# A two-layer decoder trunk: first weight chunk multiplied in f32, loads and splits at the head of each layer reordered, layer loop unrolled

## The diff under test

- The layer loop is written out, so that counts in waits are constants.
- Chunk 0 (q) is no longer split: x is kept transposed in f32 as well (`x_f32`), and q is a f32 product, in two halves of K, the first after the first half of the chunk has landed. `split_done` and `hi_done` count 23 chunks a layer.
- Only the identity and x are loaded ahead of chunks 0 to 2; the small parameters, the other constants, positions and the router's follow behind chunks 2, 4, 8 and 10. Chunk 3 waits until TensorE has used chunk 0.
- TensorE's order is q, k, a, z, v, where it was a, z, q, k, v. High halves of 1 and 2 stand ahead of the decay, that of 3 behind the copies of z; the low halves of 1 and 2 ahead of the split of w_a, that of 3 ahead of the scan.
- The rope tables are made between the r tiles and the ks copies of layer 0 on ScalarE, and behind the k tiles on VectorE.

```diff
@@ sync
-            sp.dma_start(cst[:, :], constants).then_inc(tables_landed, 16)
-            sp.dma_start(cos[:, :].bitcast(I32), positions[0:1, :]...).then_inc(tables_landed, 16)
-            sp.dma_start(w_r[:, :, 0:E], ...).then_inc(tables_landed, 16)
-            sp.dma_start(x_nat[:, :, :], ...).then_inc(setup_landed, 16)
...
+            sp.dma_start(cst[:, 0:P], constants[:, 0:P]).then_inc(ident_landed, 16)
+            for t in range(TT):
+                sp.dma_start(x_nat[:, t, :], x[0, t * P:(t + 1) * P, :]).then_inc(x_landed[t], 16)
+            def tables(step):
+                if step == 2:
+                    for dst, src in small_params(0):
+                        sp.dma_start(dst, src).then_inc(small_landed, 16)
+                    sp.dma_start(cst[:, P:CONST_W], constants[:, P:CONST_W]).then_inc(const_landed, 16)
+                elif step == 4:
...
-            with sp.Fori(0, DEPTH) as layer:
+            for layer in range(DEPTH):
...
+                    elif c == STAGES:
+                        sp.wait_ge(chunk_done, before + (1 + STAGES))
+                    else:
+                        sp.wait_ge(split_done, layer * SPLIT + (c - STAGES))
+                    if c == 0:
+                        sp.dma_start(staged(c)[:, 0:4, :], src[:, 0:4, :]).then_inc(first_rows, 16)
+                        sp.dma_start(staged(c)[:, 4:8, :], src[:, 4:8, :]).then_inc(landed[0], 16)
@@ tensor
+                def first_chunk():
+                    for half in range(2):
+                        if half == 0:
+                            pe.wait_ge(act_done, A("xT10"))
+                            pe.wait_ge(dve_done, D("xT11"))
+                            pe.wait_ge(first_rows, (layer + 1) * 16)
+                        else:
+                            pe.wait_ge(landed[0], layer * (FRONT_CHUNKS // STAGES * 16) + 16)
+                        for j in range(2):
+                            for i in range(2):
+                                m = (2 * j + i) * P
+                                for k in range(4 * half, 4 * half + 4):
+                                    mm = pe.matmul(bank[:, 4 + j, i * TOK:(i + 1) * TOK], staged(0)[:, k, m:m + P],
+                                                   x_f32[:, k, :], start=(k == 0 and i == 0),
+                                                   stop=(k == KT - 1 and i == 1))
...
+                first_chunk()
+                pe.wait_ge(act_done, A("x_hi"))
+                pe.wait_ge(dve_done, D("x_lo"))
+                arrived(1)
+                ended("k0", two_tiles(6, parts(1), 0, xT))
+                ended("k1", two_tiles(7, parts(1), 1, xT))
                 pe.wait_ge(dve_done, D("wa"))
...
+                pe.wait_ge(small_landed, (layer + 1) * SMALL)
                 pe.wait_ge(act_done, A("aT"))
+                decay_inputs(0)
+                decay_inputs(1)
-                for c in range(2):
-                    arrived(c)
-                    for j in range(2):
-                        ended(f"{'qk'[c]}{j}", two_tiles(4 + 2 * c + j, parts(c), j, xT))
@@ scalar
-                x_high("xT")
-                high(0)
+                for t in range(TT):
+                    act.wait_ge(*Pn(f"xT{t}0"))
+                    act.activation(x_f32[:, 0:4, t * P:(t + 1) * P], quads(t), ACT.Copy).then_inc(act_done, 1)
+                act.wait_ge(act_done, A("xT10"))
+                act.wait_ge(dve_done, D("xT11"))
+                act.activation(xT[:, :, 0, :], x_f32, ACT.Copy, scale=X_SCALE).then_inc(act_done, 1)
+                high(1)
+                high(2)
                 act.wait_ge(*Pn("a"))
                 act.activation(aT, bank[0:RANK, 2, 0:TOK], ACT.Copy, scale=UNSCALE).then_inc(act_done, 1)
-                high(1)
...
+                high(3)
                 act.wait_ge(act_done, A("z1"))
                 act.activation(lb, zb, ACT.Abs).then_inc(act_done, 1)
...
-                high(2)
                 act.wait_ge(dve_done, D("scan"))
...
-                high(3)
                 high(4)
...
+                if layer == 0:
+                    rope_tables()
                 for t in range(TT):
                     act.wait_ge(*Pn(f"ks{t}"))
@@ vector
-                dve.wait_ge(small_ready, layer + 1)
+                for t in range(TT):
+                    dve.wait_ge(*Pn(f"xT{t}1"))
+                    V.tensor_copy(x_f32[:, 4:8, t * P:(t + 1) * P], quads(4 + t)).then_inc(dve_done, 1)
+                dve.wait_ge(act_done, A("x_hi"))
+                low_part((xT[:, :, 0, :], xT[:, :, 1, :]), x_f32, X_SCALE)
+                low(dve, before, 1)
+                low(dve, before, 2)
+                dve.wait_ge(small_landed, (layer + 1) * SMALL)
                 V.tensor_scalar(w_a16[:, 0, :, :], w_a[:, :, :], W_SCALE, None, ALU.mult).then_inc(dve_done, 1)
...
-                x_low("xT")
-                low(dve, before, 0)
-                low(dve, before, 1)
+                low(dve, before, 3)
...
-                low(dve, before, 2)
                 own("last")
...
-                low(dve, before, 3)
+                low(dve, before, 4)
```

More of the change, by code:

```diff
@@ L178 @@
 PE_PLAN = Plan([(name, 0 if name in LAST_JOB else 1) for name in
-    [f"xT{t}{c}" for t in range(TT) for c in range(2)] + ["a", "z0", "z1"]
-    + [f"{n}{j}" for n in "qk" for j in range(2)] + [f"v{c}{t}" for c in range(2) for t in range(TT)]
+    [f"xT{t}{c}" for t in range(TT) for c in range(2)] + ["q0", "q1", "k0", "k1", "a", "z0", "z1"] + [f"v{c}{t}" for c in range(2) for t in range(TT)]
     + [f"r{j}" for j in range(4)] + ["ks0", "ks1", "att0", "att1"]
@@ L194 @@
 ACT_PLAN = Plan(
-    [(f"xT{t}{c}", 1) for t in range(TT) for c in range(2)]
+    [("xT00", 1), ("xT10", 1), ("x_hi", 1)]
     + [("aT", 1), ("z0", 2), ("z1", 2), ("soft", 3), ("decay", 3)]
@@ L207 @@
 DVE_PLAN = Plan(
-    [("wa", 2)] + [(f"xT{t}{c}", 1) for t in range(TT) for c in range(2)]
[1 row of a table added]
     + [("scan", 6), ("last", 1), ("qt0", 1), ("qt1", 1), ("kt0", 2), ("kt1", 2)]
@@ L307, in build @@
         o16 = part(14336, 2048).bitcast(F16).rearrange("p (k i t) -> p k i t", k=8, i=2)
+        x_f32 = part(8192, 2048, "p (k t) -> p k t", k=KT)
         aT = area[0:RANK, 11264:11264 + TOK]
@@ L373, in halves @@
             return bank[:, b, :].rearrange("p (c t) -> p c t", c=2)
-        tables_landed = sem("tables_landed")
-        setup_landed = sem("setup_landed")
+        ident_landed = sem("ident_landed")
+        x_landed = [sem(f"x_landed{t}") for t in range(TT)]
+        const_landed, positions_landed = sem("const_landed"), sem("positions_landed")
+        router_landed = sem("router_landed")
+        first_rows = sem("first_rows_of_chunk0")
         small_landed = sem("small_landed")
-        small_ready = sem("small_ready")
         ln1_landed = sem("ln1_landed")
@@ L439, in low @@
         def low(dve, before, c):
-            dve.wait_ge(hi_done, before + (c + 1))
+            dve.wait_ge(hi_done, before // FRONT_CHUNKS * SPLIT + c)
             w = parts(c)
@@ L470, in norm_params @@
                               .rearrange("a o e -> a (o e)")).then_inc(signal, 16)
-        SETUP_LOADS = 2 + len(small_params(0))
+        SMALL = 16 * len(small_params(0))
+        SPLIT = FRONT_CHUNKS - 1
         @block.sync
@@ L477, in _ @@
             sp.reg_mov(passes_reg, 0)
-            sp.dma_start(cst[:, :], constants).then_inc(tables_landed, 16)
[L479 to L487, removed]
-            with sp.Fori(0, DEPTH) as layer:
-                before = sp.snap(layer * FRONT_CHUNKS)
+            sp.dma_start(cst[:, 0:P], constants[:, 0:P]).then_inc(ident_landed, 16)
[7 more added lines that the diff above has]
+                elif step == 4:
+                    sp.dma_start(cos[:, :].bitcast(I32), positions[0:1, :].partition_broadcast(P)
+                                 .rearrange("a o e -> a (o e)")).then_inc(positions_landed, 16)
+                elif step == 8:
+                    sp.dma_start(b_r[:, :], b_router.rearrange("(o e) -> o e", o=1).partition_broadcast(P)
+                                 .rearrange("a o e -> a (o e)")).then_inc(router_landed, 16)
+                elif step == 10:
+                    sp.dma_start(w_r[:, :, 0:E], w_router.rearrange("(k p) e -> p k e", p=P)).then_inc(router_landed, 16)
+            for layer in range(DEPTH):
+                before = layer * FRONT_CHUNKS
                 passes = sp.snap(passes_reg)
@@ L495, in _ @@
                         apart(sp)
-                    sp.wait_ge(split_done, before + (c + 1))
-                    src = w[:, bass.ds(layer, 1), :, col:col + width].rearrange("p o k c -> p (o k) c")
-                    sp.dma_start(staged(c, width), src).then_inc(landed[c % STAGES], 16)
+                    elif c == STAGES:
+                        sp.wait_ge(chunk_done, before + (1 + STAGES))
+                    else:
+                        sp.wait_ge(split_done, layer * SPLIT + (c - STAGES))
```

(115 more changed lines are left out.)

## The program it belongs to

```python
for i in range(DEPTH):                      # DEPTH = 2
    h = x @ w_in[i]
    q_g, k_g, v_g, r_g, a_g, q_d, k_d, v_d, gate_in = jnp.split(h, SPLIT_POINTS, axis=-1)
    log_a = jax.nn.log_sigmoid((a_g @ w_alpha_up[i]) + b_alpha[i]) / GLA_TAU
    o = gla_chunked(q_g, k_g, v_g, log_a)   # q*exp(b), k*exp(-b), b = cumsum(log_a) in chunks of 64
    o = o * lax.rsqrt(jnp.mean(jnp.square(o), axis=-1, keepdims=True) + RMS_EPS) * gla_norm[i]
    y_gla = (o * jax.nn.silu(r_g)) @ w_gla_o[i]
    y_att = dilated_branch(q_d, k_d, v_d, positions) @ w_att_o[i]     # rotary q and k
    g_gla, g_att = jnp.split(jax.nn.sigmoid(gate_in), 2, axis=-1)
    mix = (g_gla * y_gla + g_att * y_att) @ w_out[i]
    x = layer_norm(DN_ALPHA * x + mix, ln1_g[i], ln1_b[i])
    y_moe = grouped_moe(x, w_router, b_router, w_e_gate[i], w_e_up[i], w_e_down[i])
    x = layer_norm(DN_ALPHA * x + y_moe, ln2_g[i], ln2_b[i])
```

## Baseline

| what | value |
|---|---|
| median of 3 runs | 1602.73 us (1601.77 to 1603.5) |
| profiled execution | 1603.14 us, span 1601.4 us |
| PE / DVE / ACT busy | 1465.2 / 550.7 / 472.3 us |
| chain that ended last | PE 65%, DMA 21%, issue 5%, DVE 4%, ACT 3% |
| HBM read | 509.92 MB |
| layer 0: first chunk issued, landed | 12.22, 20.41 us |
| layer 0: x transposes begin | 13.94 us |
| layer 0: rope tables on VectorE | 9.09 to 12.1 us |
| layer 0: rope tables on ScalarE | three activations, 0.51 + 0.40 + 0.51 us, then a 1.28 us table load |
| one high half (ACT L1008), one low half (DVE L443) | 3.6, 4.4 us |

### One profiled run, no edit

How to read it: one execution, slowest core, us unless ns; L and a number is a source line. 1 busy time by engine, 2 the same in 40 slices (tenths; PEclk the granted TensorE clock), 3 DMA queues, 4 the chain that set the end, 5 groups by cost and what they waited for, 6 DMA issues and landing times.

```text
span 1601.4 us, 22887 instructions
## 1 busy us (share of the span) xinstructions
PE 1465.2 (91%) x9278; PEld 809.0 (51%) x9278; DVE 550.7 (34%) x714; ACT 472.3 (29%) x576; POOL 2.3 (0%) x7
## 2 busy tenths in 40 slices
PE   5999998999999989889679999989999999898895
PEld 4678677853344323323266785877434343333331
DVE  5639756640111011011165486557401110011002
ACT  6558755430000000000074586653300000000000
POOL 0000000000000000000000000000000000000000
PEclk9999999999999999999979999999999999999998
DMA  9624643879999999999937156457799999999994
GB/s 305 223 106 164 222 159 131 343 275 389 426 429 425 428 428 428 427 428 426 403 115 263 58 207 214 155 194 307 276 428 426 429 426 427 429 426 429 427 428 177
DMA packets 88048, 512.52 MB, mean 320 GB/s; under 512 B 13136, under 2 KB 13264, under 8 KB 63104
## 3 DMA queue, kind: packets, MB, share of 16 engines
q1 hardware_dynamic: 87360, 508.88, 78.6%
q10 hardware_dynamic: 576, 2.10, 0.3%
HBM read 509.92 MB, written 1.05 MB: 319 GB/s over the span
## 4 chain that ended last, share of the span: by engine, by line
PE 65%; DMA 21%; issue 5%; DVE 4%; ACT 3%; SPq 1%; DVEq 0%; ACTq 0%
PE bank L929 27%; PE bank L625 18%; PE bank L641 9%; DMA ring<-in_w_e_gate 8%; DMA area<-in_w_e_gate 7%; DMA ring<-in_w_e_down 4%; PE bank L916 3%; DMA area<-in_w_e_up 3%; PE bank L596 2%; PE bank L890 2%; ACT ring L1008 1%; PE bank L824 1%; DVE ring L443 1%; PE bank L794 1%; PE bank L723 1%
## 5 line engine op out<-in xcount | busy, mean ns | idle before, releaser
L929 PE MATMUL bank<-ring,area 128*64 128x512 f32 x1952 | 432.4, 595 | 35.6 <-DMA ring<-in_w_e_down 15.1
L625 PE MATMUL bank<-xT,ring 128*128 128x256 f16 x2688 | 303.6, 274 | 9.2 <-ACT area L1083 2.5
L929 PEld LDWEIGHTS bank<-ring,area 128*64 128x64 f32 x1952 | 137.1, 137 | 308.2 <-issue 250.8
L625 PEld LDWEIGHTS bank<-xT,ring 128*128 128x128 f16 x2688 | 262.2, 99 | 47.4 <-ACT lnp L1102 3.7
L443 DVE SCALAR_TENSOR_TENSOR ring<-ring 128x4096 f16<-128x4096 f32 x48 | 212.3, 4423 | 91.1 <-ACT ring L1008 91.0
L929 PE MATMUL bank<-area 128*64 128x512 f32 x736 | 166.9, 600 | 18.0 <-DMA area<-in_w_e_up 7.6
L1628 DVE TENSOR_TENSOR area<-bank,area 128x512 f32<-128x512 f32 x32 | 22.1, 691 | 465.6 <-PE bank L929 465.6
L1008 ACT ACTIVATE ring<-ring 128x4096 f16<-128x4096 f32 x48 | 173.4, 3612 | 24.3 <-PE bank L625 20.1
L1614 DVE TENSOR_TENSOR x_nat<-x_nat,bank 128x512 f32<-128x512 f32 x64 | 41.4, 682 | 263.1 <-PE bank L916 263.1
L929 PEld LDWEIGHTS bank<-area 128*64 128x64 f32 x736 | 52.8, 138 | 122.7 <-issue 98.0
L641 PE MATMUL bank<-ring,xT 128*128 128x512 f16 x480 | 104.3, 379 | 0.0
(11 more groups left out here) (182 smaller groups left out, 929.0 us busy)
## 6 DMA issues: line engine op xcount, KB each, us to landing
ring<-in_w_e_down SPq DMA_DIRECT2D x42, 2048.0 KB, 33.4
ring<-in_w_e_gate SPq DMA_DIRECT2D x40, 2048.0 KB, 34.0
ring<-in_w_e_up SPq DMA_DIRECT2D x40, 2048.0 KB, 33.0
ring<-in_w_in SPq DMA_DIRECT2D x38, 2048.0 KB, 7.9
area<-in_w_e_gate SPq DMA_DIRECT2D x18, 2048.0 KB, 31.9
area<-in_w_e_up SPq DMA_DIRECT2D x14, 2048.0 KB, 25.8
area<-in_w_e_down SPq DMA_DIRECT2D x14, 2048.0 KB, 35.6
spare<-in_w_e_up SPq DMA_DIRECT2D x10, 2048.0 KB, 37.7
```

The lines of the kernel that those rows point to most:

```text
L625: mm = pe.matmul(bank[:, b, half * TOK:(half + 1) * TOK], w[:, wi, k, col:col + P], rhs[:, k, xi, :], start=(k == 0 and n == 0), stop=(k = ...
L929: mm = pe.matmul(bank[n * SLOTS:(n + 1) * SLOTS, b, :], lhs(k), weights(c, kk)[:, n * 512:(n + 1) * 512], start=(k == 0), stop=(k == KT - 1))
```

## Expected

TensorE was taken to set the pace at each layer's head, with the once hidden decay chain now holding v; -0.5 (layer 0) + 3.6 (layer 1) - 1 (constant waits) = +2.1 us gave 1605 us, range 1596 to 1611.

## Timing with the edit

Run time stayed within half a per cent, up by 0.43%.

The changed kernel takes 1609.87 us (median of 5 runs, 1609.25 to 1611.35) against 1602.73 us: a ratio of 1.0043, 95% interval 1.0032 to 1.0054, so it is slower by about 7 us (0.4%). The profiled execution took 1609.31 us with a span of 1607.4 us, 6.0 us more than the span before.

What follows compares the result with a forecast made beforehand.

Steps and rivals of the forecast that it cites:

- a small gain in layer 0: Layer 0's head: chunk 4's gate 3.6 us sooner, less about 3 for delayed ks copies, a gain of 0.5 us.
- a loss at the head of layer 1: Layer 1's head, where chunk 0 had already landed: chunk 4's gate starts near 867.3 us, 3.6 us later.
- 1 us given back by constant wait values: Whole kernel: constants instead of registers in the waits give back about 1 us.
- The step that was too small: Decay input's end to chunk 4's gate: 2.2 us ahead, the decay chain and 5.8 behind, 29 us against 23.5 of TensorE work.
- 5.8 us behind the chain: Head of each layer: 5.8 us follow the decay chain before chunk 4's gate, part of the 29 us.
- the forecast's terms: ScalarE's decay chain: 14.05 us from first z copy to last exponential, and 3.6 us for each added high half.
- The f32 product: q at each layer's head: 32 products of 256 columns take 14 to 15 us, where 96 f16 ones took about 10.3.
- The rope tables: Layer 0 on ScalarE: moved behind the r copies, the tables delay the ks copies by about 3 us.
- The stated way to the other side: Both layers' heads: if the chain doesn't hold v, both keep 5 us more, near 1596 us; faster had chance 0.3.

## Looking back

### Why the prediction came out on the right side, and why its sum was too small

**What was forecast.** That the kernel would be a little slower, 1605 us in a range of 1596 to 1611, as the sum of a small gain in layer 0 (0.5 us), a loss at the head of layer 1 (3.6 us) and 1 us given back by constant wait values: +2.1 us. Measured were 1609.87 us, +7.1. The range holds it, and the mechanism was the right one; the size of its main term was less than half of what it is. The range is 15 us wide and reaches to both sides of the time before, the result lies near its upper end, and slower had been given no more chance than unchanged (0.35 each). So the forecast's direction says little; its account of the wait says more.

**The main cause, shown.** TensorE's new order (q, k, decay input, v) puts the decay chain directly ahead of v, where it had stood ahead of q and k. On ScalarE the z copies, a high half, the softplus, the wait for the scan, the exponentials and another high half all stand ahead of the copy of the first v tile, and the last v tile needs its bank; chunk 4's low half stands behind the same chain on VectorE. TensorE waited 3.5 us in layer 0 and 4.7 us in layer 1. With the decay ahead of k again and all else kept, the kernel took 1594.2 us, 15.7 less than the change and 0.54% less than before. With the decay left behind k, but the v copies and chunk 4's split moved ahead of the exponentials, it took 1594.7 us. Two different ways of taking the same wait away give the same time, so the wait is the cause, not the order as such. Without it the change is a gain of 8 to 9 us; with it, a loss of 7. The waits and the slower products behind them make 3.5 + 1.6 us in layer 0 and 4.7 + 2.7 us in layer 1, 12.5 of the 15.7 us. Most of the rest is in layer 0, where v's first three tiles took 1.7 us more and the stretch from the gate to the attention 1.5 us more than with the decay ahead of k.

**The step that was too small: what stands behind the wait.** The head of layer 1 was forecast 3.6 us longer and became 8.1 us longer. From the decay input's end to chunk 4's gate 29 us were forecast. It took 69.80 - 39.69 = 30.1 us in layer 0 and 870.83 - 838.46 = 32.4 us in layer 1. Two things were missing.
- The clock. The forecast had 5.8 us behind the chain, which is about the copy (0.6 us) and the last v tile at full clock (5.2 us). Behind the gap the granted clock was 0.50 in layer 1 and 0.61 in layer 0 over 4 us, and the tile took 7.9 and 6.8 us. The forecast saw the wait and not what a wait does to the products behind it.
- A table load. From the first z copy to the end of the exponentials with one high half between took 59.00 - 41.35 = 17.65 us in layer 0, just as the forecast's terms had it (14.05 + 3.6), and 858.97 - 840.11 = 18.86 us in layer 1, where a load of 1.28 us stood ahead of the first Exp (846.28 us). In the kernel before, a table load stood ahead of the transposes' copies (803.62 us), where ScalarE was waiting for TensorE anyway, and none ahead of that Exp. The changed program has no load at the head of layer 1 and one in the chain instead. Its functions there are Copy, Identity, Abs and Exp as before, so the layer loop, now written out, is the likely reason; no run put the loop back alone.

The remaining 1.1 us of layer 1 lie ahead of the decay input's end: 838.46 - 805.95 = 32.5 us from the second transposes, where about 31.4 were forecast, because q was dearer than forecast.

**The f32 product was forecast a little too cheap.** 14 to 15 us were forecast, and it took 16.5 us in both layers. The forecast's own figure, 0.12 us for each 128 columns, gives 15.4 us for the 64 records of 256 columns. In layer 1 the product also began at a granted clock of 0.50 (808 to 812 us). The product begins as soon as x is transposed, so q ended at 26.5 us in layer 0 and k at 36.9 (36.5 forecast). Split into f16 again, with the rest of the change kept, the kernel took 1623.7 us: TensorE then waited 11 us for the first split in each layer. So with q first the dearer product is the better one, by about 14 us. It is no gain over the kernel before in layer 1: there the decay input filled the time of q's split, and from the second transposes to v it took 36.1 us, against 36.8 us with the f32 product and the decay ahead of k.

**The rope tables were priced wrongly.** Moved behind the r copies they were said to delay the next copies by 3 us. From the gate to the first product that needs those copies it took 95.80 - 72.09 = 23.7 us before and 93.82 - 69.80 = 24.0 after, so 0.3 us. The rows of ScalarE in the changed kernel show why:

```profile
90.96 0.60 ACT L1090 ACTIVATE area<-bank 128x512 f32<-128x512 f32 x1 [4.64 <-PE bank L632]
91.45 0.50 ACT L1029 ACTIVATE sin<-xacc,cst 128x256 f32<-128x256 f32 x1
91.85 0.41 ACT L1030 ACTIVATE xacc<-xacc 128x256 f32<-128x256 f32 x1
92.29 0.51 ACT L1032 ACTIVATE cos<-xacc,cst 128x256 f32<-128x256 f32 x1
92.70 1.06 ACT L1098 ACTIVATE area<-bank 128x512 f32<-128x512 f32 x2
```

Sin follows Silu (L1090), and the copies follow Sin, without a table load. At the start of the kernel before, the same three activations had a load of 1.28 us behind them, 2.7 us in all, near the 3 us of the forecast. Here they take 91.45 to 92.8 us, and no load. The Trainium skill, "ScalarE: Activation LUTs", section "Table sets: the hidden batching unit", says that functions are loaded in sets, and that only a switch to another set costs a load; this trace agrees for Silu, Sin and Copy.

**Layer 0 still gained less than its gate did.** The gate began 2.3 us sooner, the attention 0.8 us sooner. The products at 100 to 104 us ran at a granted clock of 0.57 in the changed kernel, and the stretch from gate to attention took 40.9 us; with the decay ahead of k it took 102.42 - 62.99 = 39.4 us, as before. What makes the clock fall there is open. The earlier gap alone doesn't: with only the v copies moved forward, TensorE waited 3.9 us ahead of the gate, and the clock later was 1.00 from 100 to 104 us.

**Constants in the waits gave nothing that the front shows.** From the attention's first product to the gather of the experts' rows layer 1 took 1142.24 - 903.05 = 239.2 us before and 1149.49 - 909.96 = 239.5 after; the 1 us forecast isn't there. Behind that point the span is 1.3 us shorter (459.2 and 457.9 us), and no run separates the cause of that. So the 1 us has no source in the runs, and the 1.1 us that the part behind layer 1's head did gain matches it by number only.

**The stated way to the other side** was that v would not be held by the chain, giving 1596 us. Both kernels in which it isn't held took 1594 to 1595 us. Against the changed kernel both layers gained, as the forecast had it: with the decay ahead of k the gate began 6.8 us sooner in layer 0, and the head of layer 1 took 7.4 us less. Against the kernel before, the whole gain is layer 0's, where the gate began 9.1 us sooner; the head of layer 1 took 57.5 us where it had taken 56.8. The earlier start in layer 0 (transposes at 5.2 us instead of 13.9) is the likely source of it; the loads were not put back alone.

### What to carry to other kernels

When work is moved behind other work on one engine, follow what stands behind it in the program order of every other engine: here a bank's copy and a split were queued behind a chain that had been hidden. Waits of 3.5 and 4.7 us on TensorE cost 5.1 and 7.4 us, since the first products behind them ran at a lower clock; price a new gap with what follows it. Before undoing such a move, look for idle time in the chain, as the wait for the scan was here, and put the waiting copies there: that recovered as much as moving the chain forward. And compare each layer's stretch with the kernel before: a faster total can hide a head that got no faster in one of them.

### What the runs showed of the hardware

- An idle stretch of 4.70 us on TensorE was followed by 4 us at a granted clock of 0.50; the 24 products that began there took 7.89 us instead of 5.2.
- With the gap elsewhere (3.91 us ahead of chunk 4's gate) the clock came down as well (0.50 from 69 to 73 us). That kernel's ten runs spread over 1602.4 to 1611.3 us. The gap alone doesn't explain the spread: the changed kernel, with gaps in both layers, stayed within 1609.3 to 1611.4 us in five runs.
- The clock also fell with no wait longer than 0.6 us ahead: to 0.72 from 42 to 48 us in the changed kernel, behind the 16-column decay input and z, and to 0.66 from 833 to 838 us in the kernel with the v copies and chunk 4's split early. There v took 22.57 us instead of 20.88. The same stretch of that kernel's layer 0 ran at 1.00.
- A table load of 1.28 us moved from the head of layer 1 (803.62 us before) into the chain of the decay (846.28 us after), though the functions there stayed the same.
- Silu, Sin, Abs, Sin and Copy ran one behind the other on ScalarE without a table load.
